# Half of the last gate's weights behind the gathers, the gate formed in its final layout, and the last two slots gathered whole

## The chip, the cores and the metric

The kernel runs on all 8 cores of one Trainium2 chip, each core working on 32 of 256 latent tokens with its own copy of the weights in HBM. No data passes between the cores. The time is the device time of the slowest core, in microseconds. Before the change three runs gave 276.51, 276.71 and 277.09 us, so the median is 276.71 us.

## The reference

One transformer-like layer. Six modulation vectors of 1,024 numbers come from one product, silu(c) times `w_ada`; the last of them, `gt2`, is the gate of the second sub-layer. What matters here is the end of the layer:

```python
mod_lat = (jax.nn.silu(c) @ w_ada[l] + b_ada[l])[:, None, :]
sh1, sc1, gt1, sh2, sc2, gt2 = jnp.split(mod_lat, N_MOD, axis=-1)
...
h2 = modulate(rmsnorm(x_lat_new, g_norm[l, 2]), sh2, sc2)
x_lat_new = x_lat_new + gt2 * rmsnorm(peer_ffn(h2, ...), g_norm[l, 3])

def peer_ffn(h, w_q, keys, u, v):
    # product keys: 8 heads, the 16 best of 128 x 128 experts for each head and token
    ...
    act = jax.nn.gelu(jnp.einsum('td,thkd->thk', xb, u[experts]), approximate=False)
    return jnp.einsum('thk,thkd->td', gates * act, v[experts])
```

Each token has 8 heads with 16 experts each, and an expert is a row of `u` and a row of `v`, 4 KB each.

## The kernel before

Each core holds its 32 tokens four times over the 128 partitions (`REP` = 4 groups of 32 partitions, `NQ` = 32). In the expert stage a partition stands for one token and one group of heads. One partition handles 2 heads x 16 experts, which makes 32 *slots* (`SLOTS`). A slot is one indirect DMA issued by GpSimd (L423): for each of the 128 partitions it gathers one 8 KB row of `in_uv` (u and v side by side), 1 MB a slot, 32 MB in all. 15 buffers (`GBUF`) take the slots in turn, and the gather of slot s waits until slot s-15 has been used by TensorE (`row_used`) and VectorE (`dot_done`) (L419 to L421).

The stages in order of time are: load tokens and first weights; modulation and keys; attention; output projection; then `h2`, the query projection (L1178), the key scores (L1192), the choice of experts on VectorE (L866 to L877, four rounds of 8 experts, each ending with `expert_ready`, L859), and the 32 slots. Per slot VectorE forms the dot product of the u half with `h2` (L909), ScalarE the gelu (L578), VectorE the diagonal weight `wS` (L902), and TensorE adds the weighted v half into PSUM bank 4 (L1206). After the last slot there is a tail: a squared sum on ScalarE (L581), its sum over the groups on TensorE (L1214), a square root (L585), a reciprocal (L926), the final multiply and add (L927) and the store (L364).

All weights are loaded by SyncE on one queue in the order in which they are written in the program: the order of issue is the order of the queue, held back only by waits for buffers. The modulation weights `ada` are 24 pieces of 1 MB in a ring of four (`load_ada`, L298). The last four of them (20 to 23, blocks `GT2` and `GT2`+1) are those of `gt2`. SyncE issues them at L362, when `h2` is ready; they stand last in its queue, behind `wq` and `keys`. Only the output store follows. Their products are made between slot 0 and slot 1 on TensorE (`late_block`, L1210 to L1212), each followed on VectorE at slot 2 (L915 to L918) by a multiply by the gain (`ada_rows`), a broadcast by TensorE (`late_columns`) and a copy into `gg2` (`late`).

The last two slots (`HALVED`) are gathered in pieces: first both u halves, then the v half of slot 30, then the v half of slot 31 as two quarters (`gather_part`, L405 to L411). `last_uv` holds the row numbers for these pieces (L887 to L895).

Of the kernel before, what the change touches and what calls it, by code (L numbers as in the profile page):

```python
# [53 lines left out]
GT1, SC2, SH2, GT2 = 4, 6, 8, 10  # L54

# [3 lines left out]
HALVED = 2  # L59
WHOLE = SLOTS - HALVED  # L60

# [27 lines left out]
def pieces():  # L89


    ada = [(f"ada{n}", P, 4 * ADA_N) for n in range(2 * ADA_BLOCKS)]
    keyed = [(f"wk{k}", P, 8 * P) for k in range(UNITS // 2)]
    x = [(f"x{t}", P, D) for t in X_ORDER]
    wqa, wo, wq = ([(f"{name}{k}", P, n * D) for k in range(of)]
                   for name, of, n in (("wqa", 2, 4), ("wo", 2, 4), ("wq", 4, 4)))
    gain = [(f"gain{k}", REP, D) for k in range(3)]
    return (x + [("cst", P, C_END + 2 * NC)] + ada[0:4] + keyed[0:1] + ada[4:6] + keyed[1:2] + ada[6:2 * GT1] + keyed[2:4]
            + [("rotq", NQ, Q_END), ("b", 8, ADA_N), gain[0], ("tab", HD // 2, R_MASK), ("mask", P, NWIN)] + wqa + keyed[4:]
            + ada[2 * GT1:2 * SC2] + [("bias", P, 2 * NWIN), wo[0]] + ada[2 * SC2:2 * SC2 + 2] + wq[1:2]  # L100
            + ada[2 * SC2 + 2:2 * SH2] + [gain[1], ("wv", P, NC * D), wo[1]] + ada[2 * SH2:2 * SH2 + 2] + wq[0:1]
            + ada[2 * SH2 + 2:2 * GT2] + wq[2:] + [("keys", P, 2 * PH * NK), gain[2]] + ada[2 * GT2:])


def program(nc, in_d, uv_d, out_d):
# [11 lines left out]
    with whole:  # L117
# [89 lines left out]
        last_uvf, last_uv = abf[:, 0, 0:2 * HALVED + 1], ab[:, 0, 0:2 * HALVED + 1]  # L207
# [20 lines left out]
        last_ready, v_gathered = sem("last_ready"), [sem(f"v_gathered{k}") for k in range(HALVED + 1)]  # L228
        sh2_rows_ready, sh2_ready, hN_copied = sem("sh2_rows_ready"), sem("sh2_ready"), [
            sem("hN_copied_even"), sem("hN_copied_odd")]  # L230
        gathered = [sem(f"gathered{k}") for k in range(GBUF)]
        dve_step, pool_step = sem("dve_step"), sem("pool_step")
# [59 lines left out]
        def gather_buffer(k):  # L292
            place, j = ((place13, k), (place2, k - 8), (place5, k - 12))[(k >= 8) + (k >= 12)]
            return place[:, j * 2 * D:(j + 1) * 2 * D]

        @block.sync
        def _(sp):
# [63 lines left out]
            sp.dma_start(g2m[0:P:NQ, :], at["gain2"]).then_inc(g3_loaded, 16)  # L361
            load_ada(2 * GT2, 2 * ADA_BLOCKS)  # L362
            sp.wait_ge(out_ready, 1)
            sp.dma_start(out_d, fo[:, :]).then_inc(out_stored, 16)  # L364
            sp.wait_ge(out_stored, 16)

        @block.gpsimd
        def _(pool):
# [36 lines left out]
            def gather_part(s, at, first, parts, done):  # L405

                n = 2 * D // parts
                nc.gpsimd.indirect_dma_start(
                    out=gather_buffer(s % GBUF)[:, first:first + n], out_offset=None,
                    in_=uv_d.rearrange("e (k n) -> (e k) n", k=parts),  # L410
                    in_offset=bass.IndirectOffsetOnAxis(ap=last_uv[:, at:at + 1], axis=0)).then_inc(done, 16)  # L411

            for s in range(SLOTS):
                if s % TOP8 == 0:
                    pool.wait_ge(expert_ready, s // TOP8 + 1)
                if s == NC // 2:

                    pool.wait_ge(s_done, 2)
                if s >= GBUF:  # L419
                    pool.wait_ge(row_used, s - GBUF + 1)  # L420
                    pool.wait_ge(dot_done, s - GBUF + 1)  # L421
                if s < WHOLE:
                    nc.gpsimd.indirect_dma_start(  # L423
                        out=gather_buffer(s % GBUF), out_offset=None, in_=uv_d[:, :],
                        in_offset=bass.IndirectOffsetOnAxis(ap=expert[:, s:s + 1], axis=0)
                    ).then_inc(gathered[s % GBUF], 16)
                elif s == WHOLE:
                    pool.wait_ge(last_ready, 1)
                    gather_part(s, 0, 0, 2, gathered[s % GBUF])
                else:  # L430
                    gather_part(s, s - WHOLE, 0, 2, gathered[s % GBUF])
# [157 lines left out]
        def _(dve):  # L589
# [21 lines left out]
            def ada_rows(b, bank):  # L611
                dve.wait_ge(ada_used, 2 * b + 2)
                if 2 <= b < GT1:
                    dve.wait_ge(modc_done, b - 1)
                elif b >= GT1 + 2:
                    dve.wait_ge(bc_done, b - 1 - GT1)
                if b >= GT1:

                    dve.wait_ge(g1_loaded if b < SC2 else g2_loaded if b < SH2 else g3_loaded, 16)
# [119 lines left out]
            def late(b):  # L739

                k = b - GT1
                cols = slice(512 * (k % 2), 512 * (k % 2 + 1))
                dve.wait_ge(bc_done, k + 1)
                src = PB[late_bank(b)[1]]
                if b < GT2:
                    dst = gg1 if b < SC2 else g2m
                    ins = v.tensor_copy(dst[:, cols], src[:, :])
                else:
                    for g in (2 * (k % 2), 2 * (k % 2) + 1):
                        part = slice(NQ * g, NQ * (g + 1))  # L750
                        ins = v.tensor_copy(gg2[part, :], src[part, T * (g % 2):T * (g % 2 + 1)])
                ins.then_inc(late_ready, 1)
# [108 lines left out]
            for e in range(2):  # L861
# [9 lines left out]
                for j in range(2):  # L871
# [15 lines left out]
            last_experts = expf[:, 1, TOPK - HALVED:TOPK]  # L887
            own.add(v.tensor_scalar(last_uvf[:, 0:HALVED], last_experts, 2.0, None, ALU.mult))
            own.add(v.tensor_scalar(last_uvf[:, HALVED:2 * HALVED - 1], last_experts[:, 0:HALVED - 1], 2.0, 1.0,
                                    ALU.mult, ALU.add))  # L890
            for k in range(2):
                own.add(v.tensor_scalar(last_uvf[:, 2 * HALVED - 1 + k:2 * HALVED + k],
                                        last_experts[:, HALVED - 1:HALVED], 4.0, 2.0 + k, ALU.mult, ALU.add))
            own.wait()
            v.tensor_copy(last_uv, last_uvf).then_inc(last_ready, 1)  # L895

# [8 lines left out]
            for s in range(SLOTS):  # L905
                dve.wait_ge(gathered[s % GBUF], 16 * (s // GBUF + 1))
                if s:
                    dve.wait_ge(dot_done, s)
                v.tensor_tensor_reduce(products, gather_buffer(s % GBUF)[:, 0:D], h2, 1.0, 0.0, ALU.mult, ALU.add,  # L909
                                       accum_out=dots[:, s:s + 1]).then_inc(dot_done, 1)  # L910
                if 0 < s < WHOLE:
                    weigh(s - 1)
                if s >= WHOLE - 1:
# [8 lines left out]
            dve.wait_ge(late_ready, 6)  # L922
# [4 lines left out]
            v.scalar_tensor_tensor(fo[:, :], fo[:, :], arms[:, 3:4], x1s[:, :], ALU.mult, ALU.add  # L927
                                   ).then_inc(out_ready, 1)

        @block.tensor  # L930
        def _(pe):
# [31 lines left out]
            def late_columns(b):  # L963

                if SH2 <= b < GT2:
                    pe.wait_ge(sh2_rows_ready, b - SH2 + 1)
                else:
                    pe.wait_ge(rows_ready, b + 1 if b < SH2 else b - 1)
                if GT1 < b <= SH2:
                    pe.wait_ge(late_ready, b - GT1)  # L970
                elif b > GT2:
                    pe.wait_ge(late_ready, b - GT1 - 2)
                mm(PB[late_bank(b)[1]][:, :], lat, rows[:, b % 2, :], start=True, stop=True).then_inc(bc_done, 1)  # L973

            def late_block(b):
                ada_block(b, late_bank(b)[0])
                late_columns(b)
# [219 lines left out]

            for s in range(SLOTS):
                pe.wait_ge(gathered[s % GBUF], 16 * (s // GBUF + 1))
                if s >= WHOLE:  # L1200
                    pe.wait_ge(v_gathered[s - WHOLE], 16)
                pe.wait_ge(w_ready, s + 1)
                for g in range(REP):
                    if s == SLOTS - 1 and g == REP // 2:
                        pe.wait_ge(v_gathered[HALVED], 16)
# [136 lines left out]
```

## Time and profile before

| | us |
|---|---|
| median of 3 runs | 276.71 |
| profiled execution, its own time | 278.43 |
| its span on the slowest core (core 1) | 276.6 |
| spans of the other seven cores | 273.8 to 275.3 |

| core 1 | busy us | share of the span |
|---|---|---|
| TensorE | 177.8 | 64% |
| VectorE | 127.1 | 46% |
| ScalarE | 60.6 | 22% |
| GpSimd | 55.0 | 20% |
| bytes moved by DMA | 87.80 MB | mean 317 GB/s |

The span runs from the first to the last instruction of the slowest core; what lies around it is 1.8 us. The page has a row of the DMA engines' busy share in 40 slices of 6.9 us each, a row of the bytes moved in each slice, and the chain that ended last, which is read backward from the end. No engine is busy near its whole span; the DMA engines are, in nearly every slice.

### The profile page before, as it was taken

What the parts mean: (1) busy time and instruction counts of PE and PEld (TensorE: products, weight loads), DVE (VectorE), ACT (ScalarE), POOL (GpSimd) and SP (SyncE); (2) the same over time, 40 slices, a digit from 0 to 9 for tenths busy, and PEclk for the clock granted to TensorE, in tenths of its full rate; (3) what the DMA queues carried; (4) which work ended last, traced back from release to release, by engine and by line L of the source; (5) the groups of instructions that cost most, each with busy time, mean ns of one, the idle gap of its engine ahead of it and who ended that gap; (6) DMA issues with size and microseconds to landing.
All of it is one profiled execution on the core that took longest, in us unless ns stands there. A gap on an engine that the chain in (4) does not pass through costs nothing.

```text
span 276.6 us, 3456 instructions; the slowest of 8 cores (273.8 to 276.6 us)
## 1 busy us (share of the span) xinstructions
PE 177.8 (64%) x1318; PEld 89.7 (32%) x1318; DVE 127.1 (46%) x318; ACT 60.6 (22%) x143; POOL 55.0 (20%) x61
## 2 busy tenths in 40 slices
PE   0049799899999989999977920006757633433344
PEld 0006476677639856672212210001111100000011
DVE  3141653827461432103522069935399654444562
ACT  3523711743240340100322030020011000000003
POOL 2010401405000100000000017741048746000000
PEclk9999999999999999999866875555875555555555
DMA  6999999999999999999999997999999999999980
GB/s 150 308 325 342 316 337 346 333 322 339 327 332 349 322 358 360 309 320 338 339 339 331 346 304 233 299 322 344 335 334 342 342 326 346 339 336 340 342 302 23
DMA packets 12391, 87.80 MB, mean 317 GB/s; under 512 B 1796, under 2 KB 2084, under 8 KB 4184
## 3 DMA queue, kind: packets, MB, share of 16 engines
q1 hardware_dynamic: 7464, 54.04, 58.9%
q0 software_dynamic: 4912, 33.56, 36.0%
q8 instruction: 10, 0.16, 0.2%
q14 instruction: 5, 0.04, 0.0%
HBM read 87.46 MB, written 0.13 MB: 317 GB/s over the span
## 4 chain that ended last, share of the span: by engine, by line
PE 43%; DMA 37%; DVE 12%; issue 2%; ACT 2%; POOL 2%; SPq 1%; another core or an unknown queue 1%; DVEq 0%; POOLq 0%; ACTq 0%
DMA ada<-in_all 15%; DMA place<-in_uv,ab 14%; DMA place<-in_uv,expert 8%; PE PB L943 7%; PE PB L1129 6%; PE PB L999 4%; PE PB L1001 4%; PE PB L1000 4%; PE PB L1178 4%; PE PB L973 3%; PE PB L1061 2%; DVE place L909 2%; PE PB L1206 2%; PE PB L1140 1%; PE PB L1071 1%
## 5 line engine op out<-in xcount | busy, mean ns | idle before, releaser
L1206 PE MATMUL PB<-place,bias 128*32 128x256 f32 x256 | 33.4, 611 | 66.9 <-DVE bias L902 64.8
L909 DVE CUSTOM_DVE_ANT_0 place<-place,kT 128x1024 f32<-128x1024 f32 x32 | 39.2, 1225 | 26.9 <-DMA place<-in_uv,expert 25.7
L943 PE MATMUL PB<-ada,cS 128*32 128x512 f32 x192 | 30.1, 711 | 21.6 <-DMA ada<-in_all 21.6
L423 POOL DMA_INDIRECT place<-in_uv,expert x30 | 31.9, 1064 | 52.2 <-DVE expert L859 24.4
L1206 PEld LDWEIGHTS PB<-place,bias 128*32 128x32 f32 x256 | 7.5, 137 | 92.2 <-issue 92.2
L578 ACT ACTIVATE gelu<-dots 128x1 f32<-128x1 f32 x32 | 6.5, 203 | 81.2 <-DVE dots L909 80.0
L999 PE MATMUL PB<-h_hi,wk_hi 128*128 128x512 f32 (+1 forms) x64 | 23.7, 370 | 1.0 <-DVE h_lo L628 1.0
L1001 PE MATMUL PB<-h_hi,wk_lo 128*128 128x512 f32 (+1 forms) x64 | 22.9, 358 | 0.0
L1000 PE MATMUL PB<-h_lo,wk_hi 128*128 128x512 f32 (+1 forms) x64 | 22.9, 357 | 0.0
L1129 PE MATMUL PB<-place 128*128 128x384 f32 (+1 forms) x64 | 17.7, 435 | 0.0
L943 PEld LDWEIGHTS PB<-ada,cS 128*32 128x32 f32 x192 | 4.5, 118 | 33.0 <-issue 22.2
L999 PEld LDWEIGHTS PB<-h_hi,wk_hi 128*128 128x128 f32 x64 | 12.0, 188 | 5.5 <-issue 2.8
L1129 PEld LDWEIGHTS PB<-place 128*128 128x128 f32 x64 | 10.8, 190 | 7.1 <-issue 1.3
L382 POOL TENSOR_SCALAR place<-place,g1c,modc 128x256 f32<-128x256 f32 x8 | 7.0, 890 | 29.9 <-DVE g1c L651 29.9
L634 DVE TENSOR_TENSOR wk_lo<-place,wk_hi 128x512 fp32r<-128x512 f32 x16 | 11.8, 777 | 1.9 <-ACT wk_hi L462 1.9
L1001 PEld LDWEIGHTS PB<-h_hi,wk_lo 128*128 128x128 f32 x64 | 12.0, 188 | 1.3
L1000 PEld LDWEIGHTS PB<-h_lo,wk_hi 128*128 128x128 f32 x64 | 12.0, 188 | 1.1
L462 ACT CAST wk_hi<-place 128x512 fp32r<-128x512 f32 x16 | 9.3, 620 | 11.1 <-DMA place<-in_all 11.0
L373 POOL TENSOR_TENSOR arms<-stat,mhalf 128x1 f32<-128x1 f32 x3 | 1.7, 552 | 46.9 <-DVE stat L594 46.9
L973 PE MATMUL PB<-rows,rep 128*128 128x512 f32 x16 | 9.9, 715 | 1.6 <-DVE rows L621 1.6
L1178 PE MATMUL PB<-place,kTn 128*32 128x512 f32 x64 | 9.8, 779 | 0.5 <-ACT kTn L558 0.5
L902 DVE TENSOR_SCALAR bias<-rep,gelu,gate 128x32 f32<-128x32 f32 x32 | 9.6, 299 | 0.6 <-ACT gelu L578 0.5
(181 smaller groups left out, 218.6 us busy)
## 6 DMA issues: line engine op xcount, KB each, us to landing
ada<-in_all SPq DMA_DIRECT2D x24, 1024.0 KB, 17.0
place<-in_all SPq DMA_DIRECT2D x8, 2048.0 KB, 22.8
place<-in_all SPq DMA_DIRECT2D x12, 512.0 KB, 16.5
place<-in_all SPq DMA_DIRECT2D x1, 4096.0 KB, 22.9
place<-in_all SPq DMA_DIRECT2D x1, 1024.0 KB, 27.8
place<-in_uv,expert POOLq DMA_INDIRECT x30, 28.2
out_dram<-kTn SPq DMA_DIRECT2D x1, 128.0 KB, 1.7
cst<-in_all SPq DMA_DIRECT2D x1, 101.5 KB, 9.4
```

Source lines behind the costliest of these rows:

```text
L423: nc.gpsimd.indirect_dma_start(out=gather_buffer(s % GBUF), out_offset=None, in_=uv_d[:, :], in_offset=bass.IndirectOffsetOnAxis(ap=expert ...
L634: v.tensor_tensor(wk_lo[:, u, :, :], wk[:, u, :, :], wk_hi[:, u % KRING, :, :].bitcast(f32), ALU.subtract).then_inc(wk_lo_ready, 1)
L902: v.tensor_scalar(wS[:, s % 4, :], rep[:, 0:NQ], gelu[:, s:s + 1], gates[:, s:s + 1], ALU.mult, ALU.mult).then_inc(w_ready, 1)
L909: v.tensor_tensor_reduce(products, gather_buffer(s % GBUF)[:, 0:D], h2, 1.0, 0.0, ALU.mult, ALU.add, accum_out=dots[:, s:s + 1]).then_inc( ...
L943: last = mm(PB[bank][groups[g], :], cS[:, c, :], ada[:, n % RING, g, :], start=(half == 0), stop=(half == 1))
L973: mm(PB[late_bank(b)[1]][:, :], lat, rows[:, b % 2, :], start=True, stop=True).then_inc(bc_done, 1)
L999: mm(PB[bank][:, 0:n], wk_hi[:, u % KRING, e, :], h_hi[:, c, 0:n], start=(c == 0), stop=False)
L1000: mm(PB[bank][:, 0:n], wk_hi[:, u % KRING, e, :], h_lo[:, c, 0:n], start=False, stop=False)
L1001: last = mm(PB[bank][:, 0:n], wk_lo[:, u, e, :], h_hi[:, c, 0:n], start=False, stop=(c == NC - 1))
L1129: last = mm(out[:, 0:n], hN[:, t, c * P:(c + 1) * P], PT[:, t, 0:n], start=(t == 0), stop=(t == 2))
L1178: last = mm(PB[1][groups[g], :], h2T[:, c, :], wq[c // 4][:, c % 4, 512 * g:512 * (g + 1)], start=(c == 0), stop=(c == NC - 1))
L1206: last = mm(PB[4][groups[g], 0:T], wS[:, s % 4, :], gather_buffer(s % GBUF)[:, D + T * g:D + T * (g + 1)], start=(s == 0), stop=(s == SLOT ...
```

## The change

1. The weights of `gt2` are laid out anew. The first half (input rows 0 to 511) is still pieces 20 and 21 of the ring on SyncE's queue. The second half is eight pieces `gate0` to `gate7` of 256 KB (one chunk of 128 input rows, one half of each group's 256 output columns). GpSimd issues them, after its last gather.
2. The gate is formed in the layout of the output: `gate_part` multiplies by a broadcast column of `cS`, so that all 32 rows of a group hold the same gate, in PSUM banks 6 and 7, one for each half of the output columns. The rows, their multiplication by the gain, the broadcast and the copies go. The gain is spread by four small products (`spread_gain`) and copied once into `gg2`.
3. TensorE forms the first half of the gate ahead of slot 0; three late pieces stand ahead of slot 31, two behind it, one behind the sum of squares, and the last two at the end.
4. Slots 30 and 31 are gathered whole, like the others. `last_uv`, its five VectorE instructions and `gather_part` go.
5. The end on VectorE works on two halves of 128 columns, each with two operations, and each stored by a DMA of its own.

```diff
@@ pieces
-    ada = [(f"ada{n}", P, 4 * ADA_N) for n in range(2 * ADA_BLOCKS)]
+    ada = [(f"ada{n}", P, 4 * ADA_N) for n in range(2 * GT2 + GATE_EARLY)]
+    gates = [(f"gate{k}", P, D // 2) for k in range(len(GATE_LATE))]
@@ SyncE
-            sp.dma_start(g2m[0:P:NQ, :], at["gain2"]).then_inc(g3_loaded, 16)
-            load_ada(2 * GT2, 2 * ADA_BLOCKS)
-            sp.wait_ge(out_ready, 1)
-            sp.dma_start(out_d, fo[:, :]).then_inc(out_stored, 16)
-            sp.wait_ge(out_stored, 16)
+            sp.dma_start(g2m[0:1, :], at["gain2"]).then_inc(g3_loaded, 16)
+            load_ada(2 * GT2, 2 * GT2 + GATE_EARLY)
+            for h in range(2):
+                sp.wait_ge(out_ready, h + 1)
+                sp.dma_start(out_d[:, P * h:P * (h + 1)], fo[:, P * h:P * (h + 1)]).then_inc(out_stored, 16)
+            sp.wait_ge(out_stored, 32)
@@ GpSimd
-                if s < WHOLE:
-                    nc.gpsimd.indirect_dma_start(
-                        out=gather_buffer(s % GBUF), out_offset=None, in_=uv_d[:, :],
...
-            for s in range(WHOLE, SLOTS - 1):
-                gather_part(s, HALVED + s - WHOLE, D, 2, v_gathered[s - WHOLE])
-            for k in range(2):
-                gather_part(SLOTS - 1, 2 * HALVED - 1 + k, D + k * D // 2, 4, v_gathered[HALVED - 1 + k])
+                nc.gpsimd.indirect_dma_start(
+                    out=gather_buffer(s % GBUF), out_offset=None, in_=uv_d[:, :],
+                    in_offset=bass.IndirectOffsetOnAxis(ap=expert[:, s:s + 1], axis=0)
+                ).then_inc(gathered[s % GBUF], 16)
+            pool.wait_ge(ada_used, 2 * GT2)
+            for k, (c, h) in enumerate(GATE_LATE):
+                pool.dma_start(gate_weights(c)[:, c % 2, h, :], at[f"gate{k}"]).then_inc(gate_loaded[k], 16)
@@ VectorE
                 if s == 2:
-                    for b in (GT2, GT2 + 1):
-                        ada_rows(b, late_bank(b)[0])
-                        late(b)
+                    dve.wait_ge(bc_done, GT2 - GT1 + 1)
+                    v.tensor_copy(gg2[:, :], PB[0][:, 0:T]).then_inc(late_ready, 1)
...
-            v.scalar_tensor_tensor(fo[:, :], fo[:, :], arms[:, 3:4], x1s[:, :], ALU.mult, ALU.add
-                                   ).then_inc(out_ready, 1)
+            for h in range(2):
+                cols = slice(P * h, P * (h + 1))
+                dve.wait_ge(gate_done, h + 1)
+                own.link(v.scalar_tensor_tensor(fo[:, cols], fo[:, cols], arms[:, 3:4], PB[6 + h][:, 0:P],
+                                                ALU.mult, ALU.mult))
+                v.tensor_tensor(fo[:, cols], fo[:, cols], x1s[:, cols], ALU.add).then_inc(out_ready, 1)
@@ TensorE
+            def gate_part(c, h):
+
+                for g in range(REP):
+                    last = mm(PB[6 + h][groups[g], 0:P], cS[:, c, 0:1].to_broadcast([P, NQ]),
+                              gate_weights(c)[:, c % 2, h, P * g:P * (g + 1)], start=(c == 0), stop=(c == NC - 1))
+                return last
...
+            spread_gain()
+            for m in range(GATE_EARLY):
+                n = 2 * GT2 + m
+                pe.wait_ge(ada_loaded[n % RING], 16 * (n // RING + 1))
+                for c in (2 * m, 2 * m + 1):
+                    for h in range(2):
+                        gate_part(c, h)
...
             for s in range(SLOTS):
                 pe.wait_ge(gathered[s % GBUF], 16 * (s // GBUF + 1))
-                if s >= WHOLE:
-                    pe.wait_ge(v_gathered[s - WHOLE], 16)
+                if s == SLOTS - 1:
+                    for k in range(GATE_FIRST):
+                        gate_late(k)
                 pe.wait_ge(w_ready, s + 1)
...
-                if s == 0:
-                    for b in (GT2, GT2 + 1):
-                        late_block(b)
+            for k in (GATE_FIRST, GATE_FIRST + 1):
+                gate_late(k)
             pe.wait_ge(fsq_done, 1)
+            pe.wait_ge(late_ready, 5)
             mm(PB[0][:, 0:1], rep, stat[:, S_F:S_F + 1], start=True, stop=True).then_inc(fsum_done, 1)
+            gate_late(GATE_FIRST + 2)
+            for k in (GATE_FIRST + 3, GATE_FIRST + 4):
+                gate_late(k).then_inc(gate_done, 1)
```

How the instructions stand. SyncE's queue, its last rows, before: behind `keys` come the gain, the four pieces of the last gate, and the store.

```order
L358 DMA place<-in_all 128x2048
L361 DMA g2m<-in_all 4x1024
L303 DMA ada<-in_all 128x2048 x4
L364 DMA out_dram<-kTn 128x256
L117 UNCONDITIONAL_BRANCH
```

The same rows of the changed kernel:

```order
L364 DMA place<-in_all 128x2048
L367 DMA g2m<-in_all 1x1024
L309 DMA ada<-in_all 128x2048 x2
L371 DMA out_dram<-kTn 128x128 x2
L119 UNCONDITIONAL_BRANCH
```

Two of the four 1 MB pieces are gone from the end of SyncE's queue, and the store is two halves. GpSimd's program from the expert stage on, before:

```order
L423 DMA place<-in_uv,expert 128x2048 x30
L408 DMA place<-in_uv,ab 128x1024 x3
L408 DMA place<-in_uv,ab 128x512 x2
L117 UNCONDITIONAL_BRANCH
```

And with the change:

```order
L421 DMA place<-in_uv,expert 128x2048 x32
L427 DMA ada<-in_all 128x512 x8
L119 UNCONDITIONAL_BRANCH
```

The missing 2 MB stand here as eight pieces, behind all 32 gathers. TensorE from the key scores (`place,sh`) to the end, before (L1206 is the slots, L943 the gate's products):

```order
L1192 MATMUL PB<-place,sh 32x128 x16
L1206 MATMUL PB<-place,bias 32x256 x4
L943 MATMUL PB<-ada,cS 32x512 x4
L951 MATMUL PB<-brow,cst 32x128 x4
L943 MATMUL PB<-ada,cS 32x512 x4
L973 MATMUL PB<-rows,rep 128x512
L943 MATMUL PB<-ada,cS 32x512 x4
L951 MATMUL PB<-brow,cst 32x128 x4
L943 MATMUL PB<-ada,cS 32x512 x4
L973 MATMUL PB<-rows,rep 128x512
L1206 MATMUL PB<-place,bias 32x256 x124
L1214 MATMUL PB<-stat,rep 128x1
```

With the change (L1212 is the slots, L954 `gate_part`, L968 `spread_gain`):

```order
L1185 MATMUL PB<-place,sh 32x128 x16
L968 MATMUL PB<-g2m,cst 32x256 x4
L954 MATMUL PB<-ada,cS 32x128 x32
L962 MATMUL PB<-brow,cst 32x128 x8
L1212 MATMUL PB<-place,bias 32x256 x124
L954 MATMUL PB<-ada,cS 32x128 x12
L1212 MATMUL PB<-place,bias 32x256 x4
L954 MATMUL PB<-ada,cS 32x128 x8
L1220 MATMUL PB<-stat,rep 128x1
L954 MATMUL PB<-ada,cS 32x128 x12
```

The gate's work between slots 0 and 1 is gone; half of it stands ahead of all slots and half around the last one.

## Rows read from the trace of the kernel before

**Rows 1.** The page, parts 2 and 3: DMA by 40 slices, bytes by queue.
```profile
DMA  6999999999999999999999997999999999999980
GB/s 150 308 325 342 316 337 346 333 322 339 327 332 349 322 358 360 309 320 338 339 339 331 346 304 233 299 322 344 335 334 342 342 326 346 339 336 340 342 302 23
q1 hardware_dynamic: 7464, 54.04, 58.9%
q0 software_dynamic: 4912, 33.56, 36.0%
```

**Rows 2.** The chain that ended last, core 1: start us, us, what.
```profile
204.48 22.64 DMA place<-in_uv,expert
...
231.32 38.49 DMA place<-in_uv,ab
```

**Rows 3.** Core 1 by stretches: busy us (instructions) per engine, PEclk, DMA share, GB/s.
```profile
149.00:160.00 11.00, 10.27 (x68) 2.52 (x60) 0.00 (x0) 1.12 (x4) 0.00 (x0) 0.73 0.99 335
...
165.00:166.00 1.00, 0.00 (x0) 0.00 (x0) 0.93 (x7) 0.00 (x0) 0.89 (x1) 0.64 0.50 188
166.00:167.00 1.00, 0.00 (x0) 0.00 (x0) 0.97 (x5) 0.00 (x0) 0.73 (x2) 0.50 0.23 98
167.00:168.00 1.00, 0.00 (x0) 0.00 (x0) 0.93 (x4) 0.00 (x0) 0.73 (x2) 0.50 0.16 66
...
230.00:262.00 32.00, 10.81 (x80) 2.29 (x80) 14.75 (x31) 2.03 (x10) 4.82 (x4) 0.50 0.99 341
262.00:268.00 6.00, 2.93 (x24) 0.91 (x24) 3.60 (x8) 0.41 (x2) 0.00 (x0) 0.50 0.98 315
```

**Rows 4.** The gathers, L423, core 1: ns min/median/max, first and last start us.
```profile
L423 POOL DMA_INDIRECT place<-in_uv,expert x30: 933/939/1900, 165.1 to 223.9; - x30
```

**Rows 5.** The same line on core 4.
```profile
L423 POOL DMA_INDIRECT place<-in_uv,expert x30: 933/940/1826, 161.6 to 222.1; - x30
```

**Rows 6.** DMA by queue, core 4, from 164.2 to 170 us: packets, MB, share.
```profile
q0 software_dynamic: 185, 1.41, 70.1%
q1 hardware_dynamic: 89, 0.57, 26.5%
```

**Rows 7.** DMA by queue, core 0, from 165.8 to 170 us.
```profile
q1 hardware_dynamic: 25, 0.13, 7.5%
```

**Rows 8.** Core 0 by stretches, columns as in rows 3.
```profile
168.00:170.00 2.00, 0.00 (x0) 0.00 (x0) 1.86 (x7) 0.00 (x0) 1.69 (x2) 0.50 0.97 410
```

**Rows 9.** Spans and mean clock of cores.
```profile
core 0: 273.9 us, clock 0.779
core 1: 276.6 us, clock 0.784
...
core 4: 273.8 us, clock 0.792
core 5: 274.6 us, clock 0.800
```

**Rows 10.** DMA of core 1 from 264 to 276.6 us, 40 slices of 0.315 us.
```profile
GB/s 273 260 260 247 299 273 286 338 416 403 390 403 416 416 351 208 156 104 39 26 26 0 0 0 0 0 0 0 0 0 0 0 0 0 0 88 302 26 0 0
```

**Rows 11.** Core 1 in order of time, 262 to 276.6 us: start us, us, instruction.
```profile
269.05 1.22 DVE L909 CUSTOM_DVE_ANT_0 place<-place,kT 128x1024 f32<-128x1024 f32 x1
...
269.90 2.30 PE L1206 MATMUL PB<-place,bias 128*32 128x256 f32 x16 [1.81 <-DMA place<-in_uv,ab]
...
270.55 0.30 DVE L902 TENSOR_SCALAR bias<-rep,gelu,gate 128x32 f32<-128x32 f32 x1 [0.27 <-ACT gelu L578]
...
272.77 0.58 PE L1214 MATMUL PB<-stat,rep 128*128 128x1 f32 x2 [0.57 <-ACT PB L581]
273.39 0.26 ACT L585 ACTIVATE stat<-PB,stat 128x1 f32<-128x1 f32 x1 [0.67 <-PE PB L1214]
...
273.88 0.49 DVE L927 SCALAR_TENSOR_TENSOR kTn<-kTn,arms 128x256 f32<-128x256 f32 x1
274.40 0.35 SPq L364 DMA_DIRECT2D out_dram<-kTn  x1
```

**Rows 12.** The page, part 6: DMA issues, KB each, median us to landing.
```profile
place<-in_uv,ab POOLq DMA_INDIRECT x5, 37.7
out_dram<-kTn SPq DMA_DIRECT2D x1, 128.0 KB, 1.7
```

**Rows 13.** Core 1, VectorE and TensorE, 186 to 206 us, grouped: busy, mean ns.
```profile
L943 PE MATMUL PB<-ada,cS 128*32 128x512 f32 x32 | 5.8, 808 | 0.0
```

More of the change, by code:

```diff
@@ L54 @@
 GT1, SC2, SH2, GT2 = 4, 6, 8, 10
+GATE_EARLY = 2
+GATE_LATE = [(c, h) for c in range(2 * GATE_EARLY, NC) for h in range(2)]
+GATE_FIRST = 3
 SLOTS = 2 * TOPK
 GBUF = 15
-HALVED = 2
-WHOLE = SLOTS - HALVED
 C_ID, C_HM, C_I16, C_G0, C_LN, C_BIN, C_ONE, C_ALL, C_LAM, C_END = (
@@ L96, in pieces @@
                    for name, of, n in (("wqa", 2, 4), ("wo", 2, 4), ("wq", 4, 4)))
-    gain = [(f"gain{k}", REP, D) for k in range(3)]
+    gain = [(f"gain{k}", REP if k < 2 else 1, D) for k in range(3)]
     return (x + [("cst", P, C_END + 2 * NC)] + ada[0:4] + keyed[0:1] + ada[4:6] + keyed[1:2] + ada[6:2 * GT1] + keyed[2:4]
@@ L231, in program @@
         gathered = [sem(f"gathered{k}") for k in range(GBUF)]
+        gate_loaded, gate_done = [sem(f"gate_loaded{k}") for k in range(len(GATE_LATE))], sem("gate_done")
         dve_step, pool_step = sem("dve_step"), sem("pool_step")
@@ L743, in late @@
                 dve.wait_ge(bc_done, k + 1)
[L744 to L752, printed above, removed]
+                dst = gg1 if b < SC2 else g2m
+                v.tensor_copy(dst[:, cols], PB[late_bank(b)[1]][:, :]).then_inc(late_ready, 1)
             late(GT1)
@@ L886, in _ @@
             gates = gate[:, :, :].rearrange("p e k -> p (e k)")
[L887 to L895, printed above, removed]
             def weigh(s):
@@ L963, in late_columns, with gate_bias, spread_gain @@
             def late_columns(b):
-                if SH2 <= b < GT2:
+                if b >= SH2:
                     pe.wait_ge(sh2_rows_ready, b - SH2 + 1)
                 else:
-                    pe.wait_ge(rows_ready, b + 1 if b < SH2 else b - 1)
+                    pe.wait_ge(rows_ready, b + 1)
                 if GT1 < b <= SH2:
                     pe.wait_ge(late_ready, b - GT1)
-                elif b > GT2:
-                    pe.wait_ge(late_ready, b - GT1 - 2)
                 mm(PB[late_bank(b)[1]][:, :], lat, rows[:, b % 2, :], start=True, stop=True).then_inc(bc_done, 1)
-            def late_block(b):
-                ada_block(b, late_bank(b)[0])
-                late_columns(b)
+            def gate_part(c, h):
[3 more added lines that the diff above has]
+                return last
+            def gate_bias(h):
+                for g in range(REP):
+                    k, first = GT2 - GT1 + g // 2, T * (g % 2) + P * h
+                    mm(PB[6 + h][groups[g], 0:P], ident[0:8, k:k + 1].to_broadcast([8, NQ]),
+                       brow[:, first:first + P], start=False, stop=False)
+            def spread_gain():
+                pe.wait_ge(g3_loaded, 16)
+                for g in range(REP):
+                    last = mm(PB[0][groups[g], 0:T], cst[0:1, C_ALL:C_ALL + 1].to_broadcast([1, NQ]),
+                              g2m[0:1, T * g:T * (g + 1)], start=True, stop=True)
+                last.then_inc(bc_done, 1)
             def keys_unit(u):
@@ L1298 @@
     shared |= {f"gain{k}": gain[k] for k in range(3)}
-    shared |= {f"ada{n}": ada[n] for n in range(2 * ADA_BLOCKS)}
+    shared |= {f"ada{n}": ada[n] for n in range(2 * GT2)}
+    last_gate = a["w_ada"][0][:, 5 * D:].reshape(4, 2, P, REP, 2, P).transpose(0, 2, 1, 4, 3, 5)
+    shared |= {f"ada{2 * GT2 + m}": last_gate[m] for m in range(GATE_EARLY)}
+    shared |= {f"gate{k}": last_gate[c // 2][:, c % 2, h] for k, (c, h) in enumerate(GATE_LATE)}
+    shared["gain2"] = gain[2][:1]
     shared |= {f"wk{k}": wk[k] for k in range(UNITS // 2)}
```

35 lines of the change are left out of this document (13 added, 22 removed).

## Prediction

> **What bounds the kernel now.** I read the slices of the page first. The DMA row stands at nine tenths or more in every slice but the first, the two at the end and one in between, at roughly 340 GB/s [rows 1]. The chain of waits agrees: its last 65 us before the tail are two waits for gathers [rows 2]. So bytes set the time, and what a change of order is worth is read where the transfer engines are not full. There are two such places. The first lies between the weights and the gathers: on core 1 the rate is 335 GB/s up to 160 us, and 188, 98 and 66 GB/s in the three microseconds from 165 [rows 3]. SyncE's queue holds 54.04 MB in all, and the page's slices up to 166 us (24 of 6.9 us) add up to 53.9 MB, so that queue, whose last entries are the four pieces of the last gate, has just run empty there [rows 1]. GpSimd issued its first gather at 165.1 [rows 4], and the bytes come back some 2.9 us later, at 168. The second place is the tail: the bytes of core 1 end at 270.6 us (21 slices of 0.315 us behind 264) [rows 10] and the span ends at 276.6, 6.0 us later, with nothing moving but the store.
>
> Core 1 is the slowest of the eight because its gathers begin last. On core 4 the first gather is issued at 161.6 [rows 5], and when gathers move (from 164.2) SyncE's queue still has 0.57 MB to move [rows 6]; on core 0 it is 0.13 MB [rows 7]. There the queue has no hole at all. Core 4 ends at 273.8 us and core 1 at 276.6 [rows 9].
>
> **The change, part by part.**
>
> *2 MB leave SyncE's queue.* They are 2.10 million bytes, at 335 GB/s 6.3 us [rows 3]. What releases the first gather is the chain projection, scores, choice of experts; none of it waits for the last gate, and the weights it does need stand earlier in the same queue. So the first gather starts when it did, and SyncE's queue runs empty 6.3 us earlier. On core 1, where nothing of it is left when the gathers come, this is 6.3 us more without transfers. On core 4 the 0.57 MB that ran beside the first gathers are 1.7 us, so the hole is 6.3 - 1.7 = 4.6 us; on core 0 it is 6.3 - 0.4 = 5.9.
>
> *The same 2 MB stand behind the gathers.* The gathers themselves are 33.5 MB on GpSimd's queue as before. They are issued far ahead (the last pieces wait 37.7 us for their landing [rows 12]), so eight more issues of about 0.95 us each [rows 4] end some 30 us before the bytes are due: nothing. The bytes are not free. All transfers of the core share the sixteen engines, which are full from 170 to 262 us [rows 3], and so the end of all bytes moves by the hole. The cost of the 2 MB lies between 5.0 us (at 410 GB/s, which core 0 moved while core 1 had its hole [rows 8]) and 7.9 us (at the 260 to 286 GB/s of core 1 at 264 to 266 us [rows 10], where smaller pieces were moved); 6.3 at the steady rate is what I take, since the thinning at the end was there before and only moves. The end of the bytes on core 1: 270.6 + 6.3 = 276.9.
>
> The Trainium skill speaks against small pieces ("DMA: Bandwidth & Descriptors", section "Measured (HBM→SBUF, 128 partitions, SWDGE, issued from GpSimd)"): batch to at least 1 MiB, and its fit is about 2.0 us fixed plus bytes over 436 GB/s. By that, taken one after the other, eight pieces of 256 KB would be 8 x 2.6 = 21 us, an estimate from the page; the pieces here are queued, and the halves and quarters of before, 0.25 to 0.5 MB, moved at 315 GB/s from 262 to 268 us [rows 3], so the sum stays with the rows.
>
> *The tail gets shorter.* Before, 6.0 us lay between the last byte and the end. After, the last bytes are gate7. Behind them come: the landing and release, 0.2; four products of 128 columns, half of the 1.1 us that a slot's four of 256 columns take (2.30 for two slots' worth [rows 11]), 0.55; two VectorE operations on 128 columns, 0.3 and 0.25 (0.49 for 256 columns [rows 11]); the store, from its issue at 274.40 to the end at 276.6, 2.2 [rows 11]; small gaps 0.1. Sum 3.6, a gain of 2.4 us. The store cannot be below the 1.7 us of its landing [rows 12]; two stores in place of one may add the issue of 0.35 us [rows 11]. So the tail is 3.1 to 4.1.
>
> *Is the last slot's own chain still covered?* Let T be the landing of slot 31, 6.3 us ahead of gate7. Dot product 1.2, accumulator and gelu 0.3, weight 0.3 with gaps: T + 2.0. Three gate pieces land at T + 2.4 and take 0.55 more: T + 2.9. Slot 1.1: T + 4.0. Square and accumulator 0.6, sum 0.6, root 0.3, reciprocal 0.2: T + 6.2 with gaps, and the three pieces behind the sum end at T + 7.3 on TensorE. VectorE's two pairs and the store: T + 10.1. By way of the bytes it is T + 6.3 + 3.6 = T + 9.9. Both are due at once; I take the later one's 0.2 into the sum for nothing but the upper end. If bytes came faster, this chain would hold the end at T + 10.1.
>
> *The middle.* Between slots 0 and 1 go 32 gate products, 5.8 us [rows 13], the rows, broadcasts and copies, some 12 us of VectorE standing at slot 2. The transfers were full all that time [rows 3], with a dozen slots in flight, so this gives nothing; nor do the 44 small products ahead of slot 0, where TensorE stands idle during the choice of experts. The five removed VectorE instructions for the row numbers lie there too. Taken at 0, bounds -0.3 and +0.3.
>
> **Sum.** Core 1 of the profiled execution: 276.6 + 6.3 - 2.4 = 280.5 us, +3.9. Core 4: 273.8 + 4.6 - 2.4 = 276.0, +2.2; core 0: +3.5. The profiled execution took 278.43 us, 1.8 more than its longest span, and 1.7 more than the median of the runs. The runs' 276.71 less 1.8 is 274.9, near core 5's 274.6 [rows 9] and not near core 1's 276.6. So in an ordinary run no core comes as late to its gathers as core 1 here, and the change costs between the two, nearer the lower: +2.9. That is 279.6 us, with an own range of 278.3 to 281.
>
> **The rivals.**
>
> *Faster: the hole is small because the gathers start earlier when no profile is taken.* The hole is 6.3 us less what SyncE's queue has left. It costs nothing on balance when 3.9 us (1.3 MB) are left at the first gather, since the tail gives 2.4. On core 4 it is 1.7. The first gather would have to be 2.2 us earlier than on the earliest core here. Its start differs by 3.5 us between cores already [rows 4, 5], which speaks for it; that TensorE ran at 0.73 of its clock in the projection [rows 3] leaves room. Against it: all eight profiled cores lie on the other side. At 3 us earlier the time is 276.71 - 0.8 = 275.9. Chance 0.10. A milder form, in which the hole and the tail cancel, gives 276.7. Chance 0.09. It has a helper: while one core of a pair has its hole its neighbour goes faster, 410 against 335 GB/s [rows 8]. But all cores now have their hole at about the same time. The Trainium skill ("DMA: Bandwidth & Descriptors", "Where 436 GB/s comes from") puts the limit of a core at about 358 GB/s, half of a stack shared by two; the rates of the rows agree, and by it the neighbour's gain is real but needs the holes apart.
>
> *Slower by much: gate pieces mix with the gathers.* If GpSimd's plain loads did not stand in line behind its gathers but moved beside them, from about 235 us on, the end of bytes is the same but slot 31 is last. Then its whole chain follows: 2.0 + 1.1 + 0.6 + 0.6 + 0.5, then VectorE 0.9 and the store 2.2, 7.9 us in place of 6.0: 276.7 + 4.9 + 1.9 = 283.5. Against it: GpSimd's DMAs of before are on one queue, q0, whose 33.56 MB are the gathers' bytes, and SyncE's on another [rows 1]. Chance 0.05.
>
> *Slower by much: the small pieces do not overlap.* Each costs at least what the 128 KB store took alone, 1.7 us [rows 12]: 13.6 us in place of 6.3, so 286.9. Chance 0.04.
>
> **How the numbers follow.** The forecast (2 MB of cover lost ahead of the gathers, a tail shorter by 2.4 us) has 0.72. A measurement of this kernel tells 0.2% (0.55 us) from no change. Faster is 0.10, within 0.2% 0.09, slower 0.72 + 0.09 = 0.81. The range reaches from 276.9, which lets the faster case and most of the equal one out, to 281.5, which takes in core 1's +3.9 and the upper bound of the late bytes, and leaves out the two far cases.
>
> **What would show it.** In the changed kernel core by core: the rate falls to nearly nothing for 4.5 to 9 us between about 159 and 168 us; the first gather is issued at the same time as before within 1 us; from then on the rate is 335 GB/s; the last gather lands some 6 us before the last byte; the last bytes end 3.6 us before the span; the wait that ends the chain is TensorE's for a gate piece. The forecast is wrong if the rate does not fall before the gathers (then something else filled it), if the first gather starts earlier, or if the stretch after the last gather is much longer than 6.3 us, which would be the small pieces. VectorE's long stand at slot 2 must be gone, without effect.

## The result, and the profile after

The changed kernel is slower: 280.31 us median of 8 runs (278.67 to 281.25) against 277.03 us of the kernel before (8 runs, 276.51 to 277.78). The ratio is 1.0117, with an interval from 1.0096 to 1.0139, or 3.2 us. On another chip the same kernel came out at 1.0156 (1.0134 to 1.0178), 4.3 us. The prediction was 279.6 us, in a range from 276.9 to 281.5. In some executions of any of these kernels some cores of one half of the chip show a lower clock and the time is near 290 us; all ratios and means below leave those out.

The page of the changed kernel, parts 2 and 3, against [rows 1] (40 slices of 7.0 us; then bytes by queue):

```profile
DMA  5999999999999999977999939999999999999993
GB/s 165 324 332 345 344 335 338 333 344 332 329 327 348 319 347 346 331 257 260 297 304 346 341 125 302 294 341 353 332 328 335 348 340 358 340 344 324 332 364 109
q1 hardware_dynamic: 7314, 51.93, 55.6%
q0 software_dynamic: 5248, 35.65, 37.7%
```

2.1 MB have gone from SyncE's queue to GpSimd's, and one slice, 160 to 167 us, has fallen to a busy share of three tenths and 125 GB/s. Before, the lowest slice there had 233. The slices from 118 to 146 us, 257 to 304 GB/s, are lower than before too, and the change moved nothing there: by 156 us this core had moved 49.8 MB, the other seven 50.6 to 51.5, and the eight cores before 50.3 to 50.9. So this core was late already when its hole began; why is open. The same place in finer stretches, on core 2, which ended last (columns as in [rows 3]):

```profile
149.00:159.00 10.00, 9.27 (x68) 2.58 (x60) 0.00 (x0) 1.12 (x4) 0.00 (x0) 0.83 0.98 342
159.00:162.00 3.00, 2.52 (x72) 1.80 (x72) 2.08 (x13) 1.68 (x5) 0.00 (x0) 1.00 0.91 374
162.00:165.00 3.00, 1.62 (x56) 1.18 (x48) 2.73 (x16) 0.00 (x0) 0.99 (x1) 1.00 0.09 33
165.00:166.00 1.00, 0.24 (x11) 0.00 (x0) 0.95 (x5) 0.00 (x0) 0.69 (x2) 1.00 0.00 0
166.00:168.00 2.00, 0.00 (x0) 0.00 (x0) 1.83 (x8) 0.00 (x0) 1.43 (x2) 0.52 0.41 66
...
170.00:230.00 60.00, 18.14 (x136) 4.16 (x136) 36.69 (x105) 5.16 (x20) 29.78 (x30) 0.50 0.99 333
```

For over four microseconds next to nothing moves, while VectorE (the third busy time in a row) is busy choosing experts; from 170 us on the rate is 333 GB/s, as before. This is the hole, read directly. The late pieces (L427: ns of one issue, first and last start, issue to landing) are issued 40 us ahead of their landing, so their issue costs nothing:

```profile
L427 POOL DMA_DIRECT2D ada<-in_all x8: 546/554/601, 229.4 to 233.2; - x8
...
DMA to landing us min/median/max: 40.3/40.8/41.1
```

The end of core 2, first the bytes in 40 slices of 0.41 us from 262 us, then the instructions, against [rows 10, 11]:

```profile
GB/s 318 338 397 338 397 358 258 358 298 179 417 397 348 288 407 387 407 407 447 397 407 387 387 397 367 338 298 119 10 0 0 0 0 0 0 73 86 159 0 0
```

```profile
269.06 1.22 DVE L884 CUSTOM_DVE_ANT_0 place<-place,kT 128x1024 f32<-128x1024 f32 x1 [1.60 <-DMA place<-in_uv,expert]
269.87 1.91 PE L954 MATMUL PB<-ada,cS 128*32 128x128 f32 x24 [1.18 <-DMA ada<-in_all]
...
271.55 1.08 PE L1212 MATMUL PB<-place,bias 128*32 128x256 f32 x8
...
273.42 0.59 PE L1220 MATMUL PB<-stat,rep 128*128 128x1 f32 x2
273.93 1.51 PE L954 MATMUL PB<-ada,cS 128*32 128x128 f32 x24
...
275.16 0.35 DVE L904 SCALAR_TENSOR_TENSOR kTn<-kTn,arms,PB 128x128 f32<-128x128 f32 x1 [0.66 <-PE PB L954]
275.54 0.29 DVE L906 TENSOR_TENSOR kTn<-kTn 128x128 f32<-128x128 f32 x1
275.75 0.34 DVE L904 SCALAR_TENSOR_TENSOR kTn<-kTn,arms,PB 128x128 f32<-128x128 f32 x1
275.86 0.92 SPq L371 DMA_DIRECT2D out_dram<-kTn  x2
```

From 269 us, when slot 31 has landed, to 272 us the rate is 387 to 447 GB/s (the last byte of the neighbour, core 3, is at 268.9 on its own time axis). The last byte is at 273.9, and the span ends at 278.5: 4.6 us. The first gate product stands under the dot product of the last slot (269.87), as it should, and its wait is the last one on the chain that ended last. Behind the sum of squares TensorE makes the products of the last three pieces (273.93, 24 at once) without a wait between them: on this core the last slot's own chain ends last, and not the last byte.

What surprised me is the row of the cores. The column is the span:

```profile
core 0: 271.8 us, clock 0.781
core 1: 275.7 us, clock 0.796
core 2: 278.5 us, clock 0.771
core 3: 273.5 us, clock 0.779
core 4: 276.4 us, clock 0.786
```

The other three are at 273.5, 271.9 and 277.2. Before, seven cores lay between 273.8 and 275.3 and one at 276.6 [rows 9 and the table of times]. Now all eight lie between 271.8 and 278.5, and some are faster than before. The time is that of the slowest.

### The profile page after: what moved, and what is told of

Read it like the earlier page. It is cut to its first block, busy times and chain, and to the rows that moved or that the text cites. A ratio compares the mean times of both kernels' runs of the same rounds, so it can differ in the third digit from the quotient of the medians.

```text
span 278.5 us, 3653 instructions; the slowest of 8 cores (271.8 to 278.5 us)
## 1 busy us (share of the span) xinstructions
PE 177.9 (64%) x1418; PEld 94.7 (34%) x1418; DVE 125.3 (45%) x311; ACT 60.7 (22%) x143; POOL 56.1 (20%) x66
## 4 chain that ended last, share of the span: by engine, by line
PE 45%; DMA 40%; issue 7%; DVE 3%; POOL 2%; ACT 1%; SPq 1%; DVEq 0%; POOLq 0%; ACTq 0%
DMA ada<-in_all 24%; DMA place<-in_uv,expert 16%; PE PB L1122 7%; PE PB L921 7%; PE PB L992 5%; PE PB L994 4%; PE PB L993 4%; PE PB L1171 3%; PE PB L1054 2%; PE PB L949 2%; PE PB L1133 2%; PE PB L1064 2%; PE PB L1212 1%; PE PB L954 1%; PE PB L1148 1%
## 5 line engine op out<-in xcount | busy, mean ns | idle before, releaser
L1212 PE MATMUL PB<-place,bias 128*32 128x256 f32 x256 | 34.1, 631 | 70.4 <-DVE bias L877 50.7
L421 POOL DMA_INDIRECT place<-in_uv,expert x32 | 33.9, 1061 | 49.6 <-PE PB L1212 23.3
L1212 PEld LDWEIGHTS PB<-place,bias 128*32 128x32 f32 x256 | 8.0, 142 | 95.2 <-issue 95.1
L921 PE MATMUL PB<-ada,cS 128*32 128x512 f32 x160 | 24.3, 692 | 19.4 <-DMA ada<-in_all 19.3
L992 PE MATMUL PB<-h_hi,wk_hi 128*128 128x512 f32 (+1 forms) x64 | 24.5, 383 | 1.0 <-DVE h_lo L620 1.0
L994 PE MATMUL PB<-h_hi,wk_lo 128*128 128x512 f32 (+1 forms) x64 | 23.6, 368 | 0.0
L1122 PE MATMUL PB<-place 128*128 128x384 f32 (+1 forms) x64 | 19.2, 461 | 0.0
L992 PEld LDWEIGHTS PB<-h_hi,wk_hi 128*128 128x128 f32 x64 | 12.7, 199 | 6.5 <-issue 3.3
L921 PEld LDWEIGHTS PB<-ada,cS 128*32 128x32 f32 x160 | 3.6, 114 | 28.0 <-issue 20.3
L615 DVE COPY rows<-PB 128x512 f32<-128x512 f32 x4 | 2.8, 692 | 16.0 <-PE PB L921 16.0
L1171 PE MATMUL PB<-place,kTn 128*32 128x512 f32 x64 | 8.8, 711 | 0.5 <-ACT kTn L550 0.5
```

What stands on the lines that cost most here:

```text
L421: nc.gpsimd.indirect_dma_start(out=gather_buffer(s % GBUF), out_offset=None, in_=uv_d[:, :], in_offset=bass.IndirectOffsetOnAxis(ap=expert ...
L921: last = mm(PB[bank][groups[g], :], cS[:, c, :], ada[:, n % RING, g, :], start=(half == 0), stop=(half == 1))
L992: mm(PB[bank][:, 0:n], wk_hi[:, u % KRING, e, :], h_hi[:, c, 0:n], start=(c == 0), stop=False)
L994: last = mm(PB[bank][:, 0:n], wk_lo[:, u, e, :], h_hi[:, c, 0:n], start=False, stop=(c == NC - 1))
L1122: last = mm(out[:, 0:n], hN[:, t, c * P:(c + 1) * P], PT[:, t, 0:n], start=(t == 0), stop=(t == 2))
L1171: last = mm(PB[1][groups[g], :], h2T[:, c, :], wq[c // 4][:, c % 4, 512 * g:512 * (g + 1)], start=(c == 0), stop=(c == NC - 1))
```

## The experiments

Each ratio is to the kernel before, run on the same chip beside the kernel. The first four share a chip, the next four another, the last two a third. Where I speak of a mean or of the slowest core, it is the mean over all timed runs of a kernel that are compared. "First byte" and "last byte" are those of GpSimd's queue (the gathers and the late pieces) in the record of transfers, one execution, mean over eight cores. Where an expectation is in us, it is on the scale of the first comparison, 277.0 us before.

**2 MB more into the hole** (`filler`). Two pieces that nothing uses, on SyncE's queue (GpSimd also waits for both behind its last gather, before it issues the late pieces; those lines are left out here):

```diff
             load_ada(2 * GT2, 2 * GT2 + GATE_EARLY)
+            for n in (22, 23):
+                sp.wait_ge(ada_used, n - RING + 1)
+                sp.dma_start(ada[:, n % RING, :, :].rearrange("p c n -> p (c n)"), at[f"ada{n - 22}"]).then_inc(ada_loaded[n % RING], 16)
```

> The changed kernel with 2 MB more on SyncE's queue, behind the two pieces of the gate: bytes that nothing uses, so 2.1 MB are moved in vain ahead of the gathers. Theory of the hole (the transfer engines have nothing to move there): they cost nothing but what runs into the first gathers, 0 to 1.5 us on 280.3, so 280.3 to 281.8. Theory of the bytes (the engines are full throughout and the change lost time elsewhere, in the tail): 6.3 us more, 286.6.

Measured: 1.0167 (1.0146 to 1.0187), 4.6 us above the kernel before; the changed kernel is at 1.0117 and 1.0156 on two other chips. That is 281.7 us on the first scale, where the theory of the hole gave 280.3 to 281.8 and the theory of the bytes 286.6. So 2.1 MB that cost 6.3 us at the steady rate cost 0.3 to 1.4 us here, as differences of ratios taken on different chips. Its core 0 in the stretches of the hole:

```profile
158.00:162.00 4.00, 1.35 (x44) 1.09 (x48) 3.62 (x20) 0.00 (x0) 0.74 (x1) 1.00 1.01 336
162.00:166.00 4.00, 1.81 (x48) 1.12 (x36) 3.69 (x17) 0.00 (x0) 3.08 (x4) 0.60 0.99 334
166.00:170.00 4.00, 0.00 (x0) 0.00 (x0) 3.62 (x20) 0.00 (x0) 3.04 (x4) 0.50 1.01 334
```

The hole is filled. And the cores are nearly even again, 278.3 to 281.1 us.

**2 MB less in the kernel before** (`drop2`). Its last two pieces and block 11 are left out:

```diff
-            load_ada(2 * GT2, 2 * ADA_BLOCKS)
+            load_ada(2 * GT2, 2 * GT2 + 2)
@@ the same for late_block, ada_rows and late: block GT2 alone
```

> The kernel before without its last two 1 MB pieces and without block 11 of the modulation, so half of the gate is a copy of the other half (part of the computation is left out); the tail is as before. Theory of the hole: 2.1 MB less, 6.3 us less to move, but the queue runs empty some 4.6 to 6 us sooner, so only what ran beside the first gathers is won: 0.4 to 1.7 us, 275.3 to 276.6. Theory of the bytes: 277.0 - 6.3 = 270.7.

Measured: 0.9992 (0.9974 to 1.0010). A kernel with 2.4% fewer bytes, bound by its bytes, is not faster. The theory of the bytes (270.7) is refuted: once the pieces are gone, the engines are not full throughout. Core 0 shows where it went:

```profile
160.00:162.00 2.00, 0.00 (x0) 0.00 (x0) 1.79 (x12) 0.00 (x0) 0.00 (x0) 0.76 0.16 66
162.00:164.00 2.00, 0.00 (x0) 0.00 (x0) 1.89 (x9) 0.00 (x0) 1.66 (x2) 0.50 0.07 8
```

It gained 0.2 us (0.5 lost to 0.7 won by the interval), less than the 0.4 to 1.7 us that I had expected. The mean over the cores did gain 1.6 us (273.4 against 274.9); the slowest core only 0.3 us (276.1 against 276.4). The cores spread here too, in a kernel with no late pieces at all.

**1 MB late** (`late1`: `GATE_EARLY` = 3, four pieces behind the gathers, two of them ahead of slot 31).

> The changed kernel with 1 MB (four pieces) behind the gathers in place of 2, 3 MB on SyncE's queue. Theory of the hole: a hole of 3.1 less 1.3 = 1.8 us; behind the landing T of the last slot its own chain of 8.0 us ends it, the late bytes end at T + 3.1 + 3.6, so the tail behind the last byte is 4.9 in place of 6.0: 277.0 + 1.8 - 1.1 = 277.7. Theory of the tail (the loss is the gate's products and two-part end, not the bytes): 280.3 less two or four products of 0.27 us each in the chain, 279 or above.

Measured: 1.0068 (1.0042 to 1.0093), 1.9 us. On the scale of 277.0 that is 278.9, by the interval 278.2 to 279.6. The theory of the hole (277.7) is missed by 1.2 us; the theory of the tail wanted 279 or above, and this run does not tell against it. The spread of the cores is back (mean +1.15, slowest +2.1 us), so the mean core is 0.5 us above the +0.7 expected and the rest is spread.

**No late bytes** (`all_early`: `GATE_EARLY` = 4, final layout, whole slots).

> The changed kernel with all 4 MB of the gate on SyncE's queue, none behind the gathers; final layout, whole slots, two-part end and store stay. Theory of the hole: no hole, but the last byte is now slot 31's, and its chain of 8.0 us stands in place of 6.0: 279.0, and the rate does not fall between the weights and the gathers more than before. If whole slots cost nothing: 277.0. If the final layout and the two-part end are what cost: 280 or above.

Measured: 1.0090 (1.0073 to 1.0107), 2.5 us, cores even. On the scale of 277.0 that is 279.5, between the 279.0 of the hole and the 280 of the final layout and its two-part end; the next two kernels part them. The distance from last byte to end is 8.4 us on every core; before it is 5.9.

**Whole slots alone** (`whole`: the kernel before with slots 30 and 31 gathered like the others).

> The kernel before with slots 30 and 31 gathered whole, nothing else. If the last slot's chain is a term of its own (8.0 us behind the last byte in place of 6.0, less the two-part end): +1.2 to +2.0 us, 1.004 to 1.007. If whole slots cost nothing and the final layout is what the all-early kernel lost: 1.000.

Measured: 1.0049 (1.0033 to 1.0064), 1.35 us, as the last slot's chain wanted; last byte to end 7.8 us.

**Final layout alone** (`halved_early`: `all_early` with the halves back).

> The changed kernel with all 4 MB of the gate early and the last two slots in halves again: what is left of the change is the final layout, the missing gate work between slots 0 and 1, and the two-part end. Theory of hole and last slot: neither is here, so as before, 1.000, with up to 0.5 us lost for the second pair of VectorE operations and the second store. If the final layout costs in itself: 1.004 or more.

Measured: 1.0016 (0.9998 to 1.0034), within the expected 0 to 0.5 us; last byte to end 6.5 us. With the two kernels above the tail adds up: 5.9, +1.9 for whole slots, +0.6 for the final layout with its two-part end, together 8.4. The time does not follow the tail to the full in `whole`, 1.35 of 1.9 us; why, I leave open. That the gate's work between slots 0 and 1 is gone shows nowhere.

**1 MB late with the slots halved** (`halved_late1`).

> 1 MB (four pieces) of the gate behind the gathers, the last two slots in halves. Theory of the hole: with 1 MB late the hole costs about 1.8 us; behind the gathers 3.1 us of late bytes and 3.6 us of tail, 3.6 behind the last byte in place of 6.0: 277 + 1.8 - 2.4 = 276.4, ratio 0.998; with the spread between cores that the hole makes, rather 1.001. Without a hole it would be 0.991.

Measured: 1.0045 (1.0023 to 1.0067), above both expected ratios (0.998, and 1.001 with the spread). The mean core is 0.2 us slower than before, the slowest 1.1 us: what the hole costs over the gain of the tail is here nearly all spread.

**Half a MB late, slots halved** (`halved_late05`).

> Half a MB (two pieces) of the gate behind the gathers, 3.5 MB early, the last two slots in halves. SyncE's queue had 0.13 to 0.57 MB left when the gathers came, so 0.5 MB less makes next to no hole. The gathers then land 1.5 us earlier and the chain of 6.0 us behind them hides the late bytes: 277 - 1.5 + 0.5 = 276.0, ratio 0.996, and faster than both kernels. If the theory is wrong and any late byte costs: 1.002 or more.

Measured: 1.0016 (0.9999 to 1.0034), the same as with no late bytes. The 1.5 us that I expected to hide did not come. Its first-to-last stretch is 104.2 us where `halved_early` has 102.2, and the tail 5.3 in place of 6.5, so it loses there what it wins behind. Three cores have a hole even here (3, 5 and 6, which fall to between 69 and 163 GB/s in some microsecond before their gathers come), others none. No complete version that I ran beats the kernel before.

**The changed kernel again, and with fewer products** (`after_again`, `fewer_products`: six of eight late `gate_part` replaced by their wait alone).

> The changed kernel unchanged, beside the one with fewer products and with the kernel before on one chip: 1.012 of the time of the kernel before, and single cores from about 270 to 279 us, where the kernel before has them within some 3 us of each other.

> The changed kernel with the products of the first six late pieces left out (they are loaded and waited for, but part of the gate is missing); only the last two are multiplied. Theory of the last slot's chain (the end comes from T + 10.1 us, over TensorE's gate products between the last slot and the end, and not from the last byte): five to six products of some 0.27 us leave it, about 1 us less, 1.008 to 1.009. Theory of the last byte: the end stands 3.6 us behind the last byte and nothing changes, 1.012.

Measured: 1.0156 (1.0134 to 1.0178) and 1.0150 (1.0120 to 1.0180). The first is above the expected 1.012; its cores lay between 274.3 and 280.8 us, and those of the kernel before beside it within 1.5 to 3.4 us of each other in each run. Without the products nothing is won: 1 us less would be 1.012, the lower end of the interval. The waits for the pieces stayed: on core 7 of `fewer_products` the last slot's product stood 1.0 us behind its finished weight, for the third piece (the columns as in [rows 11]). On that core it cost little, since TensorE waits once more for the last piece, whose weights are loaded at 277.69 after 0.34 us idle:

```profile
273.30 0.30 DVE L877 TENSOR_SCALAR bias<-rep,gelu,gate 128x32 f32<-128x32 f32 x1 [0.27 <-ACT gelu L570]
...
274.64 1.08 PE L1212 MATMUL PB<-place,bias 128*32 128x256 f32 x8 [3.27 <-DMA ada<-in_all]
...
277.69 0.20 PEld L954 LDWEIGHTS PB<-ada,cS 128*32 128x32 f32 x8 [0.34 <-DMA ada<-in_all]
```

## Why the prediction was right, and where it missed

The eight-core means put the sum together, in us:

| kernel | first byte | first to last | last to end | mean span |
|---|---|---|---|---|
| before | 165.5 | 103.2 | 5.9 | 274.6 |
| changed, first execution | 162.8 | 107.8 | 4.2 | 274.8 |
| `after_again` | 164.6 | 109.0 | 3.9 | 277.5 |
| `drop2` | 164.7 | 102.9 | 5.8 | 273.5 |
| `filler` | 165.5 | 109.9 | 4.2 | 279.6 |
| `all_early` | 165.3 | 103.3 | 8.4 | 277.0 |

- **The hole: right.** 2 MB leave a queue that had just run empty; 2 MB behind the gathers are paid nearly in full. First to last grows by 5.8 us in `after_again` and by 4.6 in the first execution; the forecast was 6.3, less the 0.4 to 1.7 us that ran beside the first gathers before. `filler` and `drop2` show it from both sides. The hole itself was shorter than the 4.5 to 9 us that I had named as its sign: in the first execution the cores stayed below 60 GB/s for 2 to 4 us, read in slices of 1 us.
- **The first gather starts when it did: near in one execution, missed in the other.** I had written that the forecast is wrong if the first gather starts earlier, and allowed 1 us. The issues of the first gather are at 162.7 us before (mean of the cores), 162.2 in `after_again`, and 160.3 in the first execution, 2.4 us earlier. There the cores were ahead before any hole: by 156 us they had moved 51.0 MB against 50.7, at 335 GB/s 0.9 us (an estimate); the rest I can't place. The first byte is 0.9 us earlier than before in `after_again`, 0.8 in `drop2` and 2.7 in the first execution, and not in `filler` or `all_early`, which have no hole. Of the 0.9, half is an earlier issue, which `filler` and `all_early` have too (162.4 and 162.2). The other half is a shorter way from issue to first byte: 2.3 us in `after_again` and 2.4 in `drop2`, against 2.8 before, 3.0 in `filler` and 3.1 in `all_early`. One execution of each is little to go by: `whole`, without a hole and on another chip, has its first byte at 163.9.
- **The tail: the term was too small.** I had 3.6 us behind the last byte; it is 3.9 on the mean in `after_again` (3.6 to 4.2 by core) and 4.2 in the first execution (3.7 to 4.6). On core 2, with its 4.6, the products of the last three pieces take until 275.1, 1.2 us behind the last byte where I had 0.75 with the landing; two pairs of VectorE operations of 0.35 and 0.29 us then stand in a row from 275.16 to 276.4, where I had counted one pair; and the end follows 2.0 us later, the two stores being issued in 0.92 us in place of 0.35. There the last slot's chain is what holds the end, as I had written for bytes that come faster (I had it at T + 10.1; it is 9.4 us from the start of the last dot product). So the tail won 1.7 to 2.0, not 2.4 us.
- **The middle at nothing: right**, by `halved_early`, whose only gain could have been there.
- **The sum on the mean core** of `after_again` is then -0.9 + 5.8 - 2.0 = +2.9 us, and the timed runs give 277.7 against 275.0. My +2.9 was for the slowest core, though, and there it is 280.3 against 276.1, +4.2. In the comparison that the forecast was made for, the mean core fits less well: the first execution gives -2.7 + 4.6 - 1.7 = +0.2, and over the eight timed runs the mean core is at 275.1 us and the slowest at 278.4. The kernel before has no cores on record for its timed runs there; from its 277.0 less the 1.8 us around the span, and the 1.1 to 1.5 us by which its slowest core lies above the mean on the other chips, I estimate 273.7 to 274.1 for its mean, so +1.0 to +1.4. That the forecast +2.9 stands so near the measured +3.2 is therefore in part luck: the sum was too large for the mean core there, and the spread, which I had left as it was, made up for it.
- **The step that failed is the sentence "all cores now have their hole at about the same time".** A hole ends 2 to 3 us after the first gather is issued, and in the first execution the cores issue it between 158.6 and 164.0 us and have the first byte between 160.5 and 166.8. In `filler` the issues lie 3.5 us apart too, but the first bytes only 1.5: with weights still in SyncE's queue, the early issues there (160.9 to 161.4 us) get their first byte after 3.6 to 4.4 us and the late ones after 1.9 to 2.1. In the changed kernel, core 0 has its first bytes at 160.5 us and core 1 none until 164.2. Core 0, then core 1:

```profile
162.00:164.00 2.00, 1.79 (x32) 0.89 (x24) 1.83 (x7) 0.00 (x0) 1.39 (x3) 0.50 1.04 418
```

```profile
162.00:164.00 2.00, 0.67 (x20) 0.37 (x16) 1.86 (x9) 0.00 (x0) 1.46 (x3) 1.00 0.00 0
```

  The early core moves 418 GB/s while its neighbour moves nothing, and ends 3.9 us sooner (271.8 against 275.7). The helper that I had named as a gain for the slowest core works for both, at different ends: the late core has its fast stretch when the early one is done. From first to last byte core 0 takes 107.4 us and core 1 107.6, so the helper does not make up for the late start. Over the four pairs of that execution the two cores differ on the mean by 2.1 us at the issue of the first gather, 3.2 at the first byte and 4.3 at the end. In the timed runs the two cores of a pair (0 and 1, 2 and 3, and so on) differ by 3.0 and 3.5 us in the changed kernel, 3.1 in `drop2`, 3.4 in `late1`, but 1.1 to 1.3 before, 1.1 in `filler` and 1.3 in `all_early`. Whenever there was a hole the slowest core lay 2.2 to 3.3 us above the mean, without one 1.0 to 1.5 (and 1.8 in `halved_late05`, where only some cores have one). That the spread comes with the hole is shown by these kernels; that it is for three quarters there at the first byte is read from the one execution above. What the neighbour adds to the differing starts was not tested by itself. Each core's times are counted from its own first instruction, so that the rows of two cores fall together is likely from how their rates answer each other, and not shown.
- **The rivals.** The late bytes mixed with the gathers only at the edge: on core 2 their first packet starts at 267.0 us and the last packet of a gather ends at 268.7. From there to the last byte it is 5.2 us on core 2 and 5.1 to 6.8 on the eight cores, where I had 6.3, so neither far case holds. The Trainium skill's fit for one transfer ("DMA: Bandwidth & Descriptors", section "Anatomy of one DMA — SWDGE (gpsimd) path") would have made them 21 us by my estimate, one after the other; queued, all eight took 6.8 us on core 2 from the first packet to the last. Two small slips in the sums of the prediction bear on none of this: 2.1 MB at 410 GB/s are 5.1 us and not 5.0, and the 4.9 us in the first far case has no working (with the 5.3 us that the forecast implies it would be 283.9, not 283.5).
- Why the two chips differ (1.0117 and 1.0156, intervals touching only between 1.0134 and 1.0139) stays open. The first byte of the one profiled execution on the first chip came 1.8 us earlier than on the other.

## What to carry to other kernels

When bytes are the bound, look for where they are not: a load moved behind the last wait is only free if the place that it leaves is still covered by others. Test it cheaply by loading something useless there; if the time hardly moves, there was a hole. And when the metric is the slowest of several cores, ask whether a change lets cores run apart: two kernels with the same mean can differ by the spread.

## What the runs showed of the hardware

- One core moved 418 GB/s while its neighbour stood at 0, against 333 to 340 when both load; the late pieces on core 2 came at up to 447 GB/s.
- In each pair of the changed kernel's first execution, the core that issued its first gather first had its first byte 1.9 us later, and its neighbour 2.8 to 3.3 us after its own issue. No run tested why.
- The Trainium skill ("DMA: Bandwidth & Descriptors", "Where 436 GB/s comes from") gives 358 GB/s as a core's share of a stack and 435 as the ceiling of its ports. The steady rate of 333 to 340 lies below the first and the lone core's 418 between the two. The slice of 447 is above the second, but at 0.41 us it is too short to tell.
- TensorE's granted clock stayed at 1.00 (2.4 GHz) through core 2's hole up to 166 us, in which it had the early gate products, and was 0.50 (1.2 GHz) from 168 to 268; the bytes ran at 333 GB/s under it. No run changed the clock alone.
